# Prologue of a diffusion trunk: modulated tiles in PSUM, a scalar chain eight blocks later, and products on zeroed tiles ahead of the first weights

**Profiler page.** How to read it: one execution, slowest core, us unless ns; L and a number is a source line. 1 busy time by engine, 2 the same in 40 slices (tenths; PEclk the granted TensorE clock), 3 DMA queues, 4 the chain that set the end, 5 groups by cost and what they waited for, 6 DMA issues and landing times.

```text
span 1615.4 us, 30914 instructions
## 1 busy us (share of the span) xinstructions
PE 1526.6 (95%) x11717; PEld 1453.1 (90%) x11717; DVE 879.9 (54%) x1813; ACT 799.3 (49%) x1461; POOL 905.5 (56%) x516
## 2 busy tenths in 40 slices
PE   6899998999999999999999999999889999999996
PEld 5899997788898999999999989788678989999996
DVE  3633203777436777712573448598873247777323
ACT  3555435677335544423586554555653444544323
POOL 2355555677572555557245555787764634555552
PEclk9999999999999999999999999999979999999998
DMA  9234346887551434434134333101123423344330
GB/s 371 83 116 131 122 127 209 303 292 271 181 157 53 128 121 128 143 133 153 42 105 147 104 92 116 39 29 41 41 81 117 143 81 110 123 129 139 131 120 39
DMA packets 58017, 209.63 MB, mean 130 GB/s; under 512 B 6320, under 2 KB 6448, under 8 KB 57648
## 3 DMA queue, kind: packets, MB, share of 16 engines
q1 hardware_dynamic: 56752, 205.96, 39.2%
q10 hardware_dynamic: 1152, 2.10, 0.3%
HBM read 200.63 MB, written 7.41 MB: 129 GB/s over the span
## 4 chain that ended last, share of the span: by engine, by line
PE 71%; issue 10%; DVE 8%; POOL 4%; ACT 4%; DMA 2%; SPq 0%; POOLq 0%; DVEq 0%; ACTq 0%
PE ps L891 6%; PE ps L892 6%; PE ps L893 6%; PE ps L799 6%; PE ps L801 6%; PE ps L800 6%; PE ps L1135 4%; PE ps L1136 4%; PE ps L1137 4%; PE ps L2875 3%; PE ps L2877 3%; PE ps L2876 3%; POOL wlo L333 3%; PE ps L403 2%; DVE ps L2448 2%
## 5 line engine op out<-in xcount | busy, mean ns | idle before, releaser
L333 POOL TENSOR_TENSOR wlo<-raw,whi 128x1024 fp32r<-128x1024 f32 (+1 forms) x191 | 484.0, 2535 | 425.5 <-ACT whi L321 425.1
L321 ACT ACTIVATE whi<-raw 128x1024 fp32r<-128x1024 f32 (+1 forms) x237 | 261.5, 1103 | 508.0 <-PE ps L801 187.1
L891 PE MATMUL ps<-hhi,whi 128*128 128x384 f32 x656 | 219.8, 335 | 2.4 <-POOL wlo L333 2.0
L965 DVE SCALAR_TENSOR_TENSOR evac<-ps,vec,evac 128x189 f32<-128x189 f32 (+3 forms) x440 | 166.5, 412 | 99.5 <-ACT evac L906 69.9
L893 PE MATMUL ps<-hhi,wlo 128*128 128x384 f32 x656 | 219.2, 334 | 0.0
L892 PE MATMUL ps<-hlo,whi 128*128 128x384 f32 x656 | 219.1, 334 | 0.0
L2640 POOL TENSOR_TENSOR wlo<-raw,whi 128x1024 fp32r<-128x1024 f32 x46 | 111.2, 2417 | 126.0 <-ACT whi L321 126.0
L2875 PE MATMUL ps<-hhi,whi 128*128 128x384 f32 x368 | 127.3, 346 | 0.7 <-POOL wlo L2640 0.7
L891 PEld LDWEIGHTS ps<-hhi,whi 128*128 128x128 f32 x656 | 123.2, 188 | 4.3 <-issue 3.2
L2877 PE MATMUL ps<-hhi,wlo 128*128 128x384 f32 x368 | 124.3, 338 | 0.0
L2876 PE MATMUL ps<-hlo,whi 128*128 128x384 f32 x368 | 124.1, 337 | 0.0
(11 more groups left out here) (372 smaller groups left out, 3576.9 us busy)
## 6 DMA issues: line engine op xcount, KB each, us to landing
raw<-w_in_in SPq DMA_DIRECT2D x98, 512.0 KB, 3.6
raw<-w_up_in SPq DMA_DIRECT2D x88, 512.0 KB, 3.5
raw<-w_ada_in SPq DMA_DIRECT2D x80, 512.0 KB, 4.6
raw<-w_down_in SPq DMA_DIRECT2D x32, 704.0 KB, 4.1
raw<-w_out_in SPq DMA_DIRECT2D x32, 512.0 KB, 3.6
first_ada<-w_ada_in SPq DMA_DIRECT2D x16, 512.0 KB, 9.2
qe<-e_keep SPq DMA_DIRECT2D x8, 512.0 KB, 6.8
s<-s_ssd_in SPq DMA_DIRECT2D x8, 256.0 KB, 4.2
```

The lines of the kernel that those rows point to most:

```text
L321: act.activation(whi[:, z.mod(SPL), 0:p.kt * P], raw[:, b.mod(RAW), 0:p.kt * P], ACT.Copy).then_inc(hi_ready, 1)
L333: pool.tensor_tensor(wlo[:, z.mod(SPL), 0:p.kt * P], raw[:, b.mod(RAW), 0:p.kt * P], whi[:, z.mod(SPL), 0:p.kt * P].bitcast(F32), ALU.subt ...
L891: pe.matmul(out, a, hhi[:, k, :], start=(k == 0), stop=False)
```

**Timings so far.**

| | us |
|---|---|
| median of 3 runs (lowest, highest) | 1612.26 (1608.88, 1614.63) |
| the profiled execution's own time | 1617.2 |
| its span in the trace | 1615.4 |
| TensorE busy in the span | 1526.6 (95%) |
| VectorE, ScalarE, GpSimd busy | 879.9, 799.3, 905.5 |

**Reference program.**

```python
ada = silu(cond) @ w_ada[0] + b_ada[0]          # cond: c_ctx and c; shift, scale, gate, ...
h   = x * (1.0 + scale) + shift                 # 384 x 1024, own shift and scale for context and latents
proj = h @ w_in                                 # 1024 x 6208: z, x/B/C, dt_raw
xbc = silu(dwconv1d_centred(proj[..., 2048:6144], conv_w) + conv_b)
dt  = softplus(proj[..., 6144:] + dt_bias)      # 2 x 32 heads: the step sizes
# then the two-way SSD scan, which reads dt and its cumulative sums
```

**Modification.** The modulated tile is written to bank 7 of PSUM, one buffer instead of two in SBUF. TensorE multiplies zeroed parts of `evac` six times ahead of the first pair of weights and four times between the first and the second, into bank 6. Every step of the step-size chain from `s == 0` to `s == 14` stands eight steps later (the mask copy 16 later).

```diff
-        hmod = put("hmod", [P, 2, TOK], F32, at=free_at + 2 * HEAD * KT_IN * P * 4)
...
+            def stay_busy(count):
+                for _ in range(count):
+                    pe.matmul(ps[:, 6, 0:TOK], evac[:, 0, 0:P], evac[:, 1, :], start=True, stop=True)
+
+            pe.wait_ge(cond_ready, 1)
+            stay_busy(6)
             pe.wait_ge(cond_ready, 2)
             condition(0, 0)
             condition(0, 1)
             columns(0)
+            stay_busy(4)
             condition(1, 0)
...
         def first_dve(dve):
+            hmod = ps[:, 7, 0:TOK]
...
                 dve.wait_ge(x_in, x_count(t))
+                if t:
+                    dve.wait_ge(h_lo, t)
                 for a, b, c in SEQS:
-                    i = dve.tensor_scalar(hmod[:, t % 2, a:b], xr[:, t, a:b], ada[:, 0, DT + t, c:c + 1],
+                    i = dve.tensor_scalar(hmod[:, a:b], xr[:, t, a:b], ada[:, 0, DT + t, c:c + 1],
                                           ada[:, 0, t, c:c + 1], ALU.mult, ALU.add)
...
-                dve.tensor_tensor(hlo[:, t, :], hmod[:, t % 2, :], hhi[:, t, :].bitcast(F32), ALU.subtract).then_inc(h_lo, 1)
+                dve.tensor_tensor(hlo[:, t, :], hmod, hhi[:, t, :].bitcast(F32), ALU.subtract).then_inc(h_lo, 1)
...
# ScalarE, sin_act
-                if s == 1:
+                if s == 9:
                     rates()
-                if s == 2:
+                if s == 10:
                     rate_logs()
-                if s == 9:
+                if s == 25:
                     act.wait_ge(consts_in, 48)
                     act.activation(negtri[:], tri32[:], ACT.Copy).then_inc(tri_ready, 1)
-                if s == 11:
+                if s == 19:
                     act.activation(tri_r[:, :, :], masks[:, 3:5, :], ACT.Copy)
...
-                if s == 13:
+                if s == 21:
                     sums_exp()
# VectorE, sin_dve: s == 0, 1, 2, 3, 4, 5, 6, 10, 12, 14 become 8, 9, 10, 11, 12, 13, 14, 18, 20, 22
# TensorE, sin_pe
-                if s == 9:
+                if s == 17:
                     rate_rows()
-                if s == 11:
+                if s == 19:
                     rate_sums()
...
         @block.vector
         def _(dve):
+            dve.memset(evac[:, 0:2, :], 0.0)
             dve.memset(scond[:, :, :], 0.0).then_inc(cond_ready, 1)
```

More of the change, by code:

```diff
@@ L183, in trunk @@
         glo = put("glo", [P, FF_T, TOK], F32R, at=proj0 + nbytes([P, FF_T, TOK], F32))
-        hmod = put("hmod", [P, 2, TOK], F32, at=free_at + 2 * HEAD * KT_IN * P * 4)
-        assert free_at + 2 * HEAD * KT_IN * P * 4 + nbytes([P, 2, TOK], F32) <= rows_at, (work0, rows_at)
+        assert free_at + 2 * HEAD * KT_IN * P * 4 <= rows_at
         first_ada = put("first_ada", [P, 2 * PAIRS, KT_IN * P], F32, at=proj0)
@@ L1089, in sin_dve @@
                     conv_taps(s - 1)
-                if s == 0:
+                if s == 8:
                     dve.wait_ge(blk_done, sin_block(-1))
@@ L1100, in sin_dve @@
                     linked(dve.tensor_scalar(r[7], r[5], 0.0, None, ALU.is_equal))
-                if s == 3:
+                if s == 11:
                     linked(dve.tensor_tensor(r[5], r[5], r[7], ALU.add))
                     linked(dve.reciprocal(r[5], r[5]))
-                if s == 4:
+                if s == 12:
                     dve.wait_ge(dt_ln, 1)
@@ L1107, in sin_dve @@
                     linked(dve.tensor_tensor(r[4], r[4], r[2], ALU.mult))
-                if s == 5:
+                if s == 13:
                     linked(dve.tensor_tensor(r[4], r[4], r[5], ALU.mult))
                     linked(dve.scalar_tensor_tensor(r[7], r[0], 0.0, r[4], ALU.max, ALU.add))
-                if s == 6:
+                if s == 14:
                     dve.tensor_scalar(r[1], r[7], ea[0:64, :], -1.0, ALU.mult, ALU.mult).then_inc(dt_rows, 1)
-                if s == 10:
+                if s == 18:
                     dve.wait_ge(consts_in, 32)
@@ L1116, in sin_dve @@
                     dve.tensor_copy(small[:, 0:2 * NCH * 64], ps[:, 5, 0:2 * NCH * 64]).then_inc(dt_tok, 1)
-                if s == 12:
+                if s == 20:
                     dve.wait_ge(tok_split, 1)
@@ L1120, in sin_dve @@
                                       ALU.subtract).then_inc(tok_split, 1)
-                if s == 14:
+                if s == 22:
                     dve.wait_ge(dt_dec, 1)
```

**Forecast.** TensorE was taken to set the pace in the first 75 us, with waits for VectorE and GpSimd and a lower clock. 3.6 + 2.9 + 4 + 0.7 = 11.2 us, nearly all reaching the end: 1601.5 us, range 1597 to 1607.5.

**Effect.** Change in run time: -0.78%.

The changed kernel takes 1599.8 us (median of 9 runs, 1597.68 to 1605.99) against 1614.63 us for the kernel before, run beside it (9 runs, 1608.88 to 1617.57): ratio 0.9922, 95% interval 0.9909 to 0.9935, so 12.6 us by the ratio and 14.8 us by the medians. The two profiled executions differ by 16.7 us (spans of 1615.4 and 1598.7 us).

| point in TensorE's work | before, us | after, us | gained so far |
|---|---|---|---|
| first product of part (0, 0) | 18.43 | 16.15 | 2.3 |
| last product of part (6, 3) | 47.73 | 42.78 | 5.0 |
| first product of part (7, 0) | 51.96 | 43.48 | 8.5 |
| third product group of block 4 | 57.84 | 46.68 | 11.2 |
| last weight tile of the projection | 249.6 | 237.3 | 12.3 |

What follows compares the result with a forecast made beforehand.

Steps and rivals of the forecast that it cites:

- The hold-up at the last tile: End of the prologue: modulation into PSUM takes about 1 us, low part comes 3.6 us earlier, about 0.3 us wait left.
- The low clock behind that wait: 18 products between 51.96 and 57.84 us: TensorE keeps its higher clock, half of 5.9 us returns, 2.9 us.
- The front: Kernel start: earlier first modulated product and clock raised by products on zeroed tiles, counted 4 us in all, least certain.
- two parts: At the start: first modulated product follows second weight pair, about 2 us; clock raised by zeroed products, some 3.5 us more.
- The later chain: Table loads leave the first splits, so the 1.7 us wlo wait goes; perhaps 1 us cost eight blocks later; net 0.7 us.

**Why the time came out as forecast, and what the forecast did not see.**

The forecast was 1601.5 us, made of 3.6 + 2.9 + 4 + 0.7 = 11.2 us of gain, nearly all of it taken off a median of 1612.26 us. The kernel took 1599.8 us, 12.6 us less by the ratio and 14.8 us by the medians.

The main cause is that VectorE's modulation no longer stands still behind GpSimd's weight splits, together with a step-size chain that no longer takes back what this gains. With the tile put back into SBUF, and all else as changed, the kernel took 1610.72 us: 9.2 us of the 12.6 are gone (by the ratios). With the chain put back instead it took 1607.24 us: 6.9 us are gone. The two overlap: the tile in PSUM alone gave 5.1 us, the later chain alone nothing that can be told from none (ratio 0.9990, 0.9971 to 1.0009).

- **The hold-up at the last tile, forecast 3.6 us.** Right. With an SBUF target the modulation of tile 7 took 4.58 us beside GpSimd's split, with a PSUM target 0.86 us beside a split of 4.75 us. TensorE's wait went from 3.89 to 0.36 us, 3.5 us. The Trainium skill ("SBUF — State Buffer", section "SBUF: two separate sides") says that VectorE and GpSimd share a pair of SBUF ports, which VectorE wants for certain fast modes and for two inputs from SBUF, and that whoever starts first keeps it for a whole instruction. The traces agree: in the kernel with the tile back in SBUF even the subtraction of two SBUF operands, 0.56 us otherwise, took 2.58 us; with one operand in PSUM it took 0.56 us beside GpSimd.
- **The low clock behind that wait, forecast 2.9 us.** Right. Between the first product after the wait and the 19th, 5.88 us became 3.20 us, 2.7 us. The four traces with a wait of 3.9 us there have a granted clock of 0.58 to 0.72 from 50 to 56 us, the other four read 1.00.
- **The front, forecast 4 us.** Right in size in this pair of traces: 5.0 us by the last product ahead of the wait. Of its two parts one is shown. In the two traces with the tile in SBUF and no products the first modulated product starts 2.8 us after the second pair of weights has landed, in the two with the tile in PSUM and no products 1.0 us after it. What the products on zeros add was less sure than the forecast put it. The same prologue, traced twice in the form of before, reached that last product at 47.73 and at 44.57 us, so 3.2 us of spread stand against a term of 4 us. Without the products the changed kernel took 1602.28 us, and no more than a likely gain of 0.8 to 4.0 us comes out of the four pairs of kernels with and without them. That the products did no harm is not shown either: in the changed kernel's trace the second condition started when they ended, at 15.58 us, some 0.9 us after its weights had landed, an estimate from the landing of the transfer queued behind the first pair.
- **The later chain, forecast 0.7 us net.** As a term of the sum it held: a wait of 1.7 us at block 6 went and one of 0.6 us came at 83.88 us, 1.1 us. As the worth of moving the chain it was far too small, and this is what the forecast did not see. It took the 1.7 us as it stood in the profile of before. From the start of ScalarE's stretch with four table loads until the weights of block 6 were split, 12.8 us passed with the tile in SBUF and in PSUM alike. TensorE came there after 11.1 us in the kernel before, part of it at the low clock, but after 9.3 us with the tile in PSUM. With the tile in PSUM and the chain at its old steps the wait was therefore 3.4 us, and the clock fell behind it, to 0.71 on average over 4 us. From block 4 to the last block a kernel with the tile in PSUM took 196.0 us with the chain at its old steps and 191.7 us at its new ones: 4.3 us, not 0.7 us. So keeping what the first two terms gained depended in good part on moving the chain, and the sum does not say so.
- **What was in no step.** By the end of the projection the trace had gained 12.3 us, and another 4.2 us came in the SSD stage behind it, 168.0 us before and 163.8 us after. TensorE waited less there for weights of the conditioning (2.7 instead of 5.6 us) and for split weights (1.0 instead of 2.5 us). In the eight traces this stretch took 165.7 to 168.0 us with the chain at its old steps and 163.8 to 165.4 us at its new ones. Whether the chain's place causes that was not isolated; one trace per kernel doesn't settle 2 us.

Added up along the path, the four terms came to 3.5 + 2.7 + 5.0 + 1.1 = 12.3 us in the traces, against 11.2 us forecast; most of the difference lies in the front, the term that varies most from execution to execution. The 16.7 us by which the two spans differ are more than the 12.6 us of the timed runs: the trace of before is of an execution of 1617.2 us, 2.6 us above its median, and that of the changed kernel of one 0.8 us above its own.

**What to carry to other kernels.**

A short VectorE instruction that ends just after a GpSimd instruction beside it, and is much longer than elsewhere in the trace, is held up, not slow; a PSUM target or operand, where a bank is free, let it through here (4.58 to 0.86 us). When a change removes a wait, price the waits behind it anew, from what the other engine needs from its own start to its own end: the 1.7 us at block 6 was 12.8 us of ScalarE's and GpSimd's work against 11.1 us of TensorE's, and became 3.4 us when TensorE needed 9.3 us. For a change made of parts that feed one path, leave each out of the whole as well as trying it alone: the later chain was worth nothing measurable alone and 6.9 us in the whole. And before a few us are read off one pair of traces, compare two traces of a stretch that is the same in both kernels: here they differed by up to 3.2 us at the start of the kernel.

**What the runs showed of the hardware that was not expected.**

The same prologue, in two kernels that differ only from block 4 on, got its upper clock 3.3 us after the second pair landed (15.49 to 18.8 us) in one execution and 9.7 us after it (15.27 to 25 us) in the other, with TensorE busy for 4.51 and 4.73 of the 5 us from 15 to 20 us. The prologue of before differed as much, 11.5 us in its own trace (15.61 to 27.1 us) and 6.1 us with the later chain alone (14.29 to 20.4 us):

```profile
24.42 1.08 PE L463 MATMUL ps<-first_ada,scond 128*32 128x128 f32 x16
...
27.53 0.64 PE L463 MATMUL ps<-first_ada,scond 128*32 128x128 f32 x16
```

```profile
18.36 1.08 PE L463 MATMUL ps<-first_ada,scond 128*32 128x128 f32 x16
...
20.70 0.64 PE L463 MATMUL ps<-first_ada,scond 128*32 128x128 f32 x16
```

In the four traces with the products on zeros already the first condition ran at the upper clock. What decides the time of the rise in the others was not found. The clock column of the windows reads 1.00 in all of them, as in the table of before for 10 to 30 us: there, before the first change that it records, the distance between products (0.32 us against 0.17 us) tells the clock, not the column.

The rest of the kernel, which the change doesn't touch, varied as well. From the first product of the SSD output projection to the end, the eight traces took 1190.7 to 1201.4 us, and their mean granted clock goes roughly with it: 0.981 in the shortest and 0.971 in the longest.

```profile
core 0: 1601.4 us, clock 0.981
```

```profile
core 0: 1609.9 us, clock 0.971
```

These are the later chain alone and the kernel with the chain put back. A span of a single trace therefore says little about a difference of a few us. The stretch of it that the change touches says more, as at the last tile, but at the start of this kernel even that varied by up to 3.2 us.
